# Attention on one core: the products with v in two longer runs per pair of steps

### What does this kernel compute?

```python
def stick_breaking(q, k, v, sb_bias, q_pos, k_pos):
    z = jnp.einsum('bqhd,bkhd->bhqk', q, k) * (HEAD_DIM_SB ** -0.5)
    z = z + sb_bias[None, :, None, None]
    mask = k_pos[None, :] < q_pos[:, None]
    log_1mb = jnp.where(mask, jax.nn.log_sigmoid(-z), 0.0)
    suffix = lax.cumsum(log_1mb, axis=3, reverse=True) - log_1mb
    a = jnp.where(mask, jnp.exp(jax.nn.log_sigmoid(z) + suffix), 0.0)
    o = jnp.einsum('bhqk,bkhd->bqhd', a, v)
    return o
```

### Which lines change?

Per pair of steps there are 17 tiles of products with v, two products each. Before, they are issued in five runs: 4, 4 and 3 tiles in the three slots of the even step, 3 and 3 in the first two slots of the odd step. After, there are two runs: 9 tiles in the second slot of the even step and 8 in the second slot of the odd step. The copy of the pair's result out of PSUM moves from the slot of the last product to the slot behind it. The products themselves and their order are the same, and so is the last pair, whose 17 tiles stand in one run behind the last step.

```diff
-    WEIGHED = ((0, 4), (4, 8), (8, 11)), ((11, 14), (14, 17), (17, 17))
+    WEIGHED = ((0, 0), (0, 9), (9, 9)), ((9, 9), (9, 17), (17, 17))
@@ in the ScalarE program, per slot g of a step
-                        if weighed(s, g) and weighed(s, g)[-1] == TILES - 1:
+                        if g and weighed(s, g - 1) and weighed(s, g - 1)[-1] == TILES - 1:
                             pair_out((s - 2) // 2)
```

### What does the profiler show before the change?

How to read it: one execution, slowest core, us unless ns; L and a number is a source line. 1 busy time by engine, 2 the same in 40 slices (tenths; PEclk the granted TensorE clock), 3 DMA queues, 4 the chain that set the end, 5 groups by cost and what they waited for, 6 DMA issues and landing times.

```text
span 3108.7 us, 51907 instructions
## 1 busy us (share of the span) xinstructions
PE 3046.2 (98%) x18572; PEld 2808.4 (90%) x18572; DVE 2029.9 (65%) x2725; ACT 1638.2 (53%) x2359; POOL 147.7 (5%) x277
## 2 busy tenths in 40 slices
PE   8999999799999989999999999999999999999998
PEld 6888888677777769999999999999999999999998
DVE  4222443779977987774777747777477774778745
ACT  5444311899999975443444434444344443444433
POOL 0000000222222200000000000000000000000000
PEclk9999999999999999999999999999999999999999
DMA  5324456766666645434453335434355333543432
GB/s 184 98 94 137 119 151 169 195 158 174 197 162 166 178 129 160 117 112 118 147 149 115 116 114 151 147 113 118 112 155 148 112 115 114 155 122 112 116 115 76
DMA packets 609904, 422.83 MB, mean 136 GB/s; under 512 B 40857, under 2 KB 566082, under 8 KB 609698
## 3 DMA queue, kind: packets, MB, share of 16 engines
q1 hardware_dynamic: 568676, 318.24, 36.0%
q0 software_dynamic: 20544, 67.19, 7.5%
q10 hardware_dynamic: 20512, 35.17, 3.2%
HBM read 367.26 MB, written 53.25 MB: 135 GB/s over the span
## 4 chain that ended last, share of the span: by engine, by line
PE 63%; DVE 0%; issue 0%; DVEq 0%; ACT 0%; ACTq 0%
PE pf_acc L60 21%; PE pf_acc L58 20%; PE pf_acc L59 20%; PE pf_ps_t L1710 1%; PE pf_ps_sum L1649 0%; PE pf_ps_sum L1658 0%; PE pf_ps_sum L1663 0%; PE pf_ps_t L1720 0%; PE pf_ps_t L1781 0%; DVE late_ssum L1988 0%; DVE late_u L1978 0%; DVEq L1586 0%; DVE late_c L2056 0%; DVE pf_h L2182 0%; ACT late_sq L1809 0%
## 5 line engine op out<-in xcount | busy, mean ns | idle before, releaser
L1802 ACT ACTIVATE late_w_hi<-ahead_raw 128x1024 fp32r<-128x1024 f32 x439 | 463.8, 1057 | 549.7 <-PE pf_acc L60 545.8
L60 PE MATMUL pf_acc<-pf_x_hi,late_w_lo 128*128 128x416 f32 x2080 | 734.1, 353 | 0.0
L58 PE MATMUL pf_acc<-pf_x_hi,late_w_hi 128*128 128x416 f32 x2080 | 733.1, 352 | 0.0
L59 PE MATMUL pf_acc<-pf_x_lo,late_w_hi 128*128 128x416 f32 x2080 | 726.0, 349 | 0.0
L1972 DVE TENSOR_TENSOR late_w_lo<-ahead_raw,late_w_hi 128x1024 fp32r<-128x1024 f32 x439 | 536.3, 1222 | 269.5 <-ACT late_w_hi L1802 268.7
L58 PE MATMUL pf_acc<-late_f_hi,late_w_hi 128*128 128x416 f32 x1280 | 453.7, 354 | 5.8 <-DVEq L2195 5.8
L60 PE MATMUL pf_acc<-late_f_hi,late_w_lo 128*128 128x416 f32 x1280 | 452.5, 354 | 0.0
L59 PE MATMUL pf_acc<-late_f_lo,late_w_hi 128*128 128x416 f32 x1280 | 447.9, 350 | 0.0
L59 PEld LDWEIGHTS pf_acc<-pf_x_lo,late_w_hi 128*128 128x128 f32 x2080 | 390.8, 188 | 7.9 <-issue 1.6
L58 PEld LDWEIGHTS pf_acc<-pf_x_hi,late_w_hi 128*128 128x128 f32 x2080 | 390.5, 188 | 3.7 <-issue 1.6
L60 PEld LDWEIGHTS pf_acc<-pf_x_hi,late_w_lo 128*128 128x128 f32 x2080 | 390.0, 187 | 2.3
(11 more groups left out here) (238 smaller groups left out, 4060.6 us busy)
## 6 DMA issues: line engine op xcount, KB each, us to landing
ahead_raw<-in_w_up_dram SPq DMA_DIRECT2D x220, 512.0 KB, 3.9
ahead_raw<-in_w_down_dram SPq DMA_DIRECT2D x80, 512.0 KB, 4.0
high_pages<-in_cache_k_dram POOLq DMA_DIRECT2D x128, 256.0 KB, 4.0
ahead_raw<-in_w_out_dram SPq DMA_DIRECT2D x40, 512.0 KB, 5.4
ahead_raw<-in_w_ple_gate_dram SPq DMA_DIRECT2D x40, 512.0 KB, 4.0
high_pages<-in_cache_v_dram POOLq DMA_DIRECT2D x64, 256.0 KB, 3.7
at_kT<-in_cache_v_dram POOLq DMA_DIRECT2D x64, 256.0 KB, 5.2
ahead_raw<-in_w_down_dram SPq DMA_DIRECT2D x40, 384.0 KB, 3.5
```

Of the source, the lines that this page charges most:

```text
L58: nc.tensor.matmul(out, stat_hi, mov_hi, start=first, stop=False)
L59: nc.tensor.matmul(out, stat_hi, mov_lo, start=False, stop=False)
L60: return nc.tensor.matmul(out, stat_lo, mov_hi, start=False, stop=last)
L1802: nc.scalar.activation(w_hi[k % 4][:, :], raw[k % 4][:, :], ACT.Copy).then_inc(hi_split, 1)
```

### How long did it take before?

| what | value |
|---|---|
| time, median of 3 runs | 3110.92 us (3110.59 to 3111.39) |
| the profiled execution: its own time, its span | 3110.72 us, 3108.7 us |
| granted TensorE clock, mean | 0.995 |
| PE busy over the span | 3046.2 us, 98% |
| DVE busy over the span | 2029.9 us, 65% |
| ACT busy over the span | 1638.2 us, 53% |
| the products with v (line 1204), first and last start | 593.6 us, 1143.1 us |

### What happened to the run time?

New time over old: 1.0067, so slower.

| kernel | median | runs | ratio to before, 95% interval |
|---|---|---|---|
| before | 3110.82 us | 3110.59 to 3111.39 | |
| after | 3131.59 us | 3130.03 to 3132.96 | 1.0067 (1.0054 to 1.0080) |

The account below looks back on a forecast made before the run. In the attention stage TensorE and ScalarE were taken to bound each other, with VectorE well below. Some 0.9 us lost in each of 14 pairs, 12.6 us, and nothing in 17 others gave 3122 us, range 3108 to 3133 us.

Parts of the forecast that it names:

- TensorE saves time: Attention stage, products with v: five runs cost 4.5 us per pair of steps, two 4.04 us, so TensorE saves 0.45 us.
- The first slot cannot pass its gain on because of the bank: Odd step: 0.81 us leave the first slot, but its second transpose needs a bank ScalarE empties only at the first cached page.
- Which of ScalarE's instructions waits: Second slot of the odd step: logits about 1.0 us later, so the sigmoid with 0.3 us of slack waits 0.8 to 1.1 us.
- The net loss per pair of steps: Some 0.9 us per pair, all in the odd step, in 14 pairs beside cached key pages: 12.6 us; even step nothing.
- Where nothing was expected: The other 17 pairs of steps, where VectorE is nearly full: no gain or loss counted.
- The rival, that TensorE keeps its lead through the banks: Attention stage: 0.45 us come off each of 31 pairs, giving 3097 us; chance of a faster kernel 0.16.

### Why was the prediction right, and where it was short?

The forecast was 3122 us, with a range of 3108 to 3133 us; 3131.59 us were measured. The direction and the mechanism came true, but 20.8 us were lost where some 11 us were forecast.

**The main cause.** The first slot of each step was emptied of products, and TensorE could not pass the freed time on. The second weight transpose of that slot needs a PSUM bank that still holds a cached page, and ScalarE copies that page only later. Before, TensorE did 0.8 to 1.0 us of products in that time; after, it stood idle: its waits for page copies went from 3.1 to 24.7 us. The same products, now in the second slot, hold back what ScalarE needs next: its waits for the transposes behind them went from 1.4 to 24.5 us. The kernel took 3131.59 us instead of 3110.82 us. With four tiles left in the first slots and the third slots emptied instead it took 3111.75 us, and TensorE's wait was 3.1 us. With the first slots emptied into the third slots, the second slot's runs as short as before, it took 3122.98 us, with 22.9 us of that wait. So emptying the first slots cost time in both places that the products were moved to. In both a longer run came with it, and no run kept the first slots filled beside a long run in the second: how the loss divides between the long run and the empty slot is not shown.

**TensorE saves time: right, and worth nothing.** The prediction had 2.13 and 1.91 us for the two runs; they took 2.12 and 1.89 us. Busy time of the products with v, as the profile counts it, fell from 153.3 to 133.7 us. None of it reached the kernel's time. Each run has a cost of its own, 0.15 us here; the products use 64-column tiles and their neighbours the full array. The Trainium skill, "TensorEngine Tiling (Array Packing)", Key Properties, states that a change of tiling mode drains the engine. That would fit the 0.15 us, but no run here shows where they come from.

**The first slot cannot pass its gain on because of the bank: right.** It is the step that carried the forecast, and the trace shows it at the named place, 0.74 and 0.87 us before the second transpose. The Trainium skill, "Perfetto Trace Analysis", Matmuls, advises matmul groups to rotate through PSUM banks so that evacuation overlaps the next group. This case shows the limit of it: three banks rotate, and without work between the transposes the rotation itself is waited for.

**Which of ScalarE's instructions waits: slightly off.** The prediction had the second slot's sigmoid wait 0.8 to 1.1 us. Mostly it is the copy of the transposed weights just ahead of that sigmoid, 0.69 to 0.91 us, since that transpose too stands behind the long run.

**The net loss per pair of steps: short, mostly by the later copy.** The prediction had the odd step lose 0.9 us and the even step nothing, because ScalarE's wait for the sample logits (1.07 us) would take the even step's delay up. That wait did shrink, from 16.2 to 4.8 us in all, but it did not take up the whole delay. Where the time goes is read from VectorE's one multiplication per step, by how much later it starts than in the kernel before. In the 27 steps in which cached key pages are transposed (4 to 15 and 33 to 47) this lag grew by 20.0 us: beside the even steps' products mostly by 0.2 to 0.6 us a step, beside the odd steps' mostly by 0.8 to 1.1 us. Without two falls of TensorE's clock, told below, that is 20.0 - 3.2 = 16.8 us, 1.25 us per pair where 0.9 was forecast: the net term per pair is the one that was mis-sized. The prediction gave no price to the other half of the change, the copy of the pair's result that moves to the next slot. With the copy put back alone and the two long runs kept, the kernel took 3124.97 us, 6.6 us less, and the lag grew by 11.7 us, 0.87 us per pair. So the products moved cost in sum nearly what was forecast, though a part of it falls into the even steps. In the second slot the copy (0.28 us of ScalarE) fits into a wait that ScalarE has anyway; in the third slot it does not. That run had no fall of the clock at the two steps either, which is part of its 6.6 us.

**What else the sum left out.** Two items make up the rest of the profiled execution's 22.4 us (16.8 + 3.2 + 2.4). TensorE's granted clock fell to 1.2 GHz in two steps: 3.2 us, by comparison with like steps at full clock. The tail behind the last step costs 2.4 us: from the last step's multiplication to the last run of products it takes 8.6 us instead of 5.4, of which the longer run is 1.1 us, half clock over the transposes and that run 1.6 us and the copy ahead of the last run 0.4 us; 0.8 us of it are won back later, by the difference of the spans. That the time still lies inside the range, near its upper end, is in part luck: the copy, the clock and the tail had no term in the sum.

**Where nothing was expected, the lag did not grow: right.** In the steps with few or no key pages VectorE sets the pace, and the lag stays at 8.56 to 8.57 us from step 15 to step 32.

**The rival, that TensorE keeps its lead through the banks:** it would have given 3097 us and is out for this kernel. With the cached pages' work moved behind the logits, which was meant to free the first slot of the wait for the bank, 29.3 us of waits for page copies remained with two long runs and 18.6 us with five (3125.39 and 3121.24 us). So a kernel with long runs and without that wait was not seen.

### What carries over to other kernels?

Work that fills a wait for a shared buffer can be nearly free where it stands and cost time elsewhere, as it did in both places tried here: before moving it, look at what the engine would wait for in the gap that it leaves. Where an engine runs in step with another through a few banks, as here, fewer and longer runs save the entry cost but make the consumer wait for what stands behind the run. When a step is moved by one slot, such as a copy out of PSUM, price it against the consumer's waits in the old and the new slot, and against who uses the buffer next.

### What had not been expected of the hardware

TensorE's clock fell to half inside the attention stage, at two steps and once more behind the last step. After a stretch with 1.06 us of 2 busy and a wait of 0.87 us, the granted clock was 0.69 and then 0.50 in the next two stretches of 2 us, and eight transposes took 1.65 us instead of 0.96. Two such falls cost 1.6 us each. The Trainium skill, "TensorE: Matmul & The Clock Gate", section "A second HAM failure mode: psum-queue depth-cycling", tells of a kernel whose small gaps between groups of matmuls made the clock change over and over; here three other steps with the same waits kept the full clock, and with the copy put back it did not fall at the two steps. What sets these two steps apart is not shown.
